# Landing places for single weight pieces, and another order of B and gate panels in a hybrid decoder block

## The chip, the cores and the metric

The kernel runs on the 8 cores of one Trainium2 chip. Each core computes 128 of the 1024 rows of the output on its own; no core waits for another. All cores read all weights. The metric is the device time of the slowest core, in microseconds (us). Before the change it was 427.38 us, the median of 3 runs (427.33 to 427.98).

## What is computed

One decoder layer in float32, for x of 1024 rows and 1024 columns, F = 2816:

```python
x = x + 0.5 * swiglu(rms_norm(x, n1), w_gate1, w_up1, w_down1)      # FFN 1
h = rms_norm(x, mix_norm)
p = h @ w_in                                # columns: B | C | v_c | q | k | v
y_conv = (B * causal_conv3(C * v_c, conv_w)) @ w_conv_out
q, k = rms_norm(q, q_norm), rms_norm(k, k_norm)      # 16 and 2 heads of 64
y_attn = sliding_window_attention(q, k, v, sinks) @ w_attn_out   # window 128
g = sigmoid(h @ w_branch_gate + b_branch_gate)       # two gates of 1024
x = x + (g[0] * y_conv + g[1] * y_attn) @ w_out      # the mixer
x = x + 0.5 * swiglu(rms_norm(x, n2), w_gate2, w_up2, w_down2)      # FFN 2
```

## The kernel before

**Pieces.** All weights come as one stream of 206 pieces of 128 x 1024 float32 (0.52 MB), in the order of their use: FFN 1 is pieces 0 to 65, the queries' panels from QP = 66, keys and values from KV = 74, the plan of the mixer from CONVP = 76 to 115, the convolution's output from YC = 116, attention's output from YA = 124, w_out from OUTP = 132, FFN 2's gate and up from UP2 = 140, its down from DOWN2 = 184 to 205. FFN 1, queries, keys and values are needed for two blocks of 128 rows (the core's own and the one before it, for the window), the rest for one.

**What happens to a piece.** SyncE (SP) transfers it to a place in SBUF. ScalarE (ACT) rounds it (`split_hi`, L652: w_hi), VectorE (DVE) makes what the rounding left (`split_lo`, L952: w_lo), and TensorE (PE) multiplies three terms in its fast form: hi by w_hi (L344), lo by w_hi (L345), hi by w_lo (L348), in `products`. Eight matmuls of 512 columns on w_hi and four on w_lo belong to a piece of FFN 1, four and two to one of FFN 2. w_hi and w_lo lie in rings of RING = 6; `ring_free` makes the split of the piece six splits later wait for PE. ACT splits five pieces ahead of PE's (`split_hi(p + AHEAD)`), DVE four. The pieces of kinds C and v (and half of w_conv_out) are not split but multiplied whole in float32 (L368), straight from where they landed.

**Places.** `raw` has 8 slots, each for a slab of two pieces, moved by one transfer of 128 rows x 8 KB. `raw_slot` deals the slots out in turn: slab s waits until both pieces of slab s - 8 are split (DVE), or multiplied (PE) if they are whole (L306). From slab S_MORE = 70 (piece 140) two more slots lie in `more`, in the memory of g2_hi and g2_lo, once attention has weighed its last group. SP issues in program order, so a wait holds back every later transfer.

**The mixer's plan.** PLAN lists the 40 pieces from CONVP on: eight times a C and a v piece (128 channels of the convolution), and between them the pieces of the two B panels (4 each) and of the four gate panels (4 each). Before: B 0 to 3 at 78 to 81, gate 0 to 3 at 84, 85, 88 and 89, B 4 to 7 at 92 to 95, gates from 98 on. B and gate panels all add up in PSUM bank 7, so the first piece of each panel waits until the one before it is read: `b_rows` (ACT, L828) copies a B panel to `hid`, `turn_b` (PE, L382) transposes it to bank 6, `times_b` (DVE, L1159) multiplies y by it; `gate` (DVE, L1228) reads a gate panel. The very first B piece waits for v_ready, since keys and values were in banks 6 and 7. At certain piece numbers the engines do attention's steps for four groups of heads: PE `scores` (L490), DVE `maximum` (L1179), ACT `exps` (L839), DVE `inverse`, GpSimd `normalize`, PE `turn_probs` (L382), ACT and DVE the probabilities' two parts (L849, L1200), PE `weigh` (L514), ACT and DVE `o_hi_part`, `o_lo_part` (L855, L1208). The keys go through `turn_keys` (PE), `k_hi_part` (ACT, L815) and `k_lo_part` (DVE, L1134). Each engine runs its instructions strictly in the order in which its loop over p wrote them: in ACT's loop of the mixer `split_hi(p + AHEAD)` comes first and `b_rows` after the keys' part; in DVE's `weights(p)` (which is `split_lo(p + AHEAD - 1)`) comes first, and `gate` just before attention's steps.

## Time and profile before

| | us |
|---|---|
| median of 3 runs (lowest, highest) | 427.38 (427.33, 427.98) |
| time of the profiled execution | 427.68 |
| its span on the slowest core, core 1 | 425.9 |
| spans of the eight cores | 425.4, 425.9, 424.9, 423.3, 425.6, 423.9, 424.0, 423.9 |
| PE, DVE, ACT busy on core 1 | 416.3, 311.2, 267.7 |
| granted TensorE clock | 1.0 (0.999 to 1.000 on every core) |

The span runs from a core's first to its last instruction; the device time of the slowest core was 1.8 us longer than its span. Rows of the profile name the engine, the line of the kernel (L652), the operation, and the tiles written and read. "Idle before" is how long the engine had nothing running ahead of that instruction, and behind the arrow stands what ended it. PE's matmuls overlap, and their ends are modelled, so PE counts as busy over short gaps.

### The profile page before, as it was taken

The numbers are of one execution on the slowest core, as the hardware profiler recorded it, in microseconds if no ns is written. First come the engines' busy times: TensorE is split into PE (matmuls) and PEld (weight loads), VectorE is DVE, ScalarE is ACT, GpSimd is POOL, SyncE is SP. The second block draws the span as 40 slices with busy tenths as digits, with TensorE's granted clock in tenths as the row PEclk, the third lists the DMA queues.
The fourth block names the chain that finished last, engine by engine and source line by source line (L and its number), as shares of the span: only waits on it lengthen the run. The fifth ranks groups of instructions, "written<-read, shape, count | busy, mean of one in ns | idle before, by whom it ended". The sixth has DMA issues, their size and how long they took to land.

```text
span 425.9 us, 5687 instructions; the slowest of 8 cores (423.3 to 425.9 us)
## 1 busy us (share of the span) xinstructions
PE 416.3 (98%) x2029; PEld 343.4 (81%) x2029; DVE 311.2 (73%) x439; ACT 267.7 (63%) x387; POOL 8.3 (2%) x9
## 2 busy tenths in 40 slices
PE   8899999999999999999999999999999999999996
PEld 5688888888888888888988888987687888888874
DVE  2768655555555445546798889899899999988875
ACT  3767544454455434536958584688578998777653
POOL 0000000000000000000000101110000000000000
PEclk9999999999999999999999999999999999999999
DMA  7999999766767676585889999899999999999990
GB/s 207 322 329 341 335 338 337 259 174 179 182 185 199 197 199 199 153 227 162 193 233 277 268 296 262 198 312 314 330 310 336 339 326 335 340 325 338 339 320 36
DMA packets 16444, 112.34 MB, mean 264 GB/s; under 512 B 1952, under 2 KB 1952, under 8 KB 3488
## 3 DMA queue, kind: packets, MB, share of 16 engines
q1 hardware_dynamic: 15984, 110.89, 83.4%
q10 hardware_dynamic: 432, 1.08, 1.9%
q8 instruction: 16, 0.26, 0.3%
q14 instruction: 12, 0.10, 0.1%
HBM read 111.44 MB, written 0.52 MB: 263 GB/s over the span
## 4 chain that ended last, share of the span: by engine, by line
PE 69%; DVE 12%; DMA 9%; ACT 6%; issue 3%; SPq 0%; ACTq 0%; DVEq 0%
PE bank L348 21%; PE bank L344 21%; PE bank L345 21%; DMA more<-w_slabs 7%; DVE w_lo L952 6%; PE bank L382 3%; PE bank L368 2%; DMA raw<-w_pieces 2%; ACT w_hi L652 2%; ACT prob L839 1%; DVE prob L1179 1%; DVE y L1152 1%; DVE g_lo L1200 1%; PE bank L514 1%; ACT h L765 0%
## 5 line engine op out<-in xcount | busy, mean ns | idle before, releaser
L952 DVE TENSOR_TENSOR w_lo<-raw,w_hi 128x1024 fp32r<-128x1024 f32 x170 | 205.5, 1237 | 42.8 <-ACT w_hi L652 42.0
L652 ACT ACTIVATE w_hi<-raw 128x1024 fp32r<-128x1024 f32 x166 | 172.1, 1059 | 94.5 <-PE bank L348 77.5
L344 PE MATMUL bank<-w_hi,h 128*128 128x512 f32 (+1 forms) x344 | 135.3, 395 | 3.0 <-DVE h L960 2.0
L345 PE MATMUL bank<-w_hi,h 128*128 128x512 f32 (+1 forms) x344 | 131.9, 385 | 0.0
L348 PE MATMUL bank<-w_lo,h 128*128 128x512 f32 (+1 forms) x344 | 96.6, 386 | 0.0
L344 PEld LDWEIGHTS bank<-w_hi,h 128*128 128x128 f32 x344 | 64.8, 188 | 17.1 <-DVE h L960 3.5
L348 PEld LDWEIGHTS bank<-w_lo,h 128*128 128x128 f32 x344 | 63.5, 188 | 13.9 <-DVE w_lo L952 0.9
L345 PEld LDWEIGHTS bank<-w_hi,h 128*128 128x128 f32 x344 | 64.8, 188 | 11.6
L345 PE MATMUL bank<-w_hi,g_lo 128*128 128x512 f32 x172 | 67.1, 390 | 0.0
L344 PE MATMUL bank<-w_hi,g_hi 128*128 128x512 f32 x164 | 65.1, 397 | 0.5 <-ACT w_hi L652 0.5
L348 PE MATMUL bank<-w_lo,g_hi 128*128 128x512 f32 x164 | 47.3, 391 | 0.1
L345 PEld LDWEIGHTS bank<-w_hi,g_lo 128*128 128x128 f32 x172 | 32.3, 188 | 6.7 <-issue 0.2
L344 PEld LDWEIGHTS bank<-w_hi,g_hi 128*128 128x128 f32 x164 | 30.8, 188 | 7.8 <-ACT w_hi L652 1.4
L348 PEld LDWEIGHTS bank<-w_lo,g_hi 128*128 128x128 f32 x164 | 30.6, 188 | 7.5 <-DVE w_lo L952 1.2
L368 PEld LDWEIGHTS bank<-h,raw 128*128 128x128 f32 x256 | 30.0, 190 | 0.7
L368 PE MATMUL bank<-h,raw 128*128 128x130 f32 x256 | 30.3, 274 | 0.0
L1025 DVE TENSOR_TENSOR g_lo<-bank,g_hi 128x512 fp32r<-128x512 f32 (+1 forms) x22 | 12.2, 556 | 22.6 <-ACT g_hi L689 22.5
L1017 DVE SCALAR_TENSOR_TENSOR hid<-bank,rs,sil 128x256 f32<-128x256 f32 x33 | 14.9, 479 | 13.0 <-ACT sil L682 13.0
L682 ACT ACTIVATE sil<-bank,rs 128x256 f32<-128x256 f32 x33 | 14.4, 471 | 14.5 <-PE bank L348 14.3
L652 ACT ACTIVATE w_hi<-more 128x1024 fp32r<-128x1024 f32 x16 | 16.6, 1057 | 6.3 <-DMA more<-w_slabs 5.1
L952 DVE TENSOR_TENSOR w_lo<-more,w_hi 128x1024 fp32r<-128x1024 f32 x16 | 18.8, 1218 | 1.9 <-ACT w_hi L652 1.9
L382 PE MATMUL bank<-cst,hid 128*128 128x128 f32 x82 | 13.3, 273 | 1.2 <-ACT hid L828 1.2
(119 smaller groups left out, 238.6 us busy)
## 6 DMA issues: line engine op xcount, KB each, us to landing
raw<-w_slabs SPq DMA_DIRECT2D x93, 1024.0 KB, 13.0
more<-w_slabs SPq DMA_DIRECT2D x8, 1024.0 KB, 23.2
raw<-w_pieces SPq DMA_DIRECT2D x3, 768.0 KB, 10.8
x<-x_rows SPq DMA_DIRECT2D x2, 512.0 KB, 19.2
x<-biases ACTq DMA_DIRECT2D x2, 512.0 KB, 8.4
raw<-first SPq DMA_DIRECT2D x2, 384.0 KB, 4.9
out<-x SPq DMA_DIRECT2D x2, 256.0 KB, 4.2
cst<-table SPq DMA_DIRECT2D x1, 256.0 KB, 19.5
```

The lines of the kernel that those rows point to most:

```text
L344: pe.matmul(dst, hi, w_hi[:, slot, cols], start=first, stop=False)
L345: pe.matmul(dst, lo, w_hi[:, slot, cols], start=False, stop=False)
L348: last = pe.matmul(dst, hi, w_lo[:, slot, cols], start=False, stop=stop)
L368: last = pe.matmul(dst, stationary, moving, start=first, stop=stop)
L382: return pe.transpose(dst, src, ident)
L514: last = pe.matmul(bank[:, 4, :], val[:, b, kv * P:(kv + 1) * P], probs[:, PT0 + b * N:PT0 + (b + 1) * N], start=b == 0 and probs is g2_hi ...
L652: nc.scalar.activation(w_hi[:, ring(p), :], raw_piece(p), ACT.Copy).then_inc(hi_made, 1)
L682: nc.scalar.activation(sil[:, c % 2, b * HC:(b + 1) * HC], src, ACT.Silu, scale=rs[:, stage, own:own + 1]).then_inc(silu_done, 1)
L839: nc.scalar.activation(prob[:, i, :], prob[:, i, :], ACT.Exp, bias=shift[:, buf, i:i + 1], scale=qk_rs[:, r:r + 1], accum_out=den[:, buf, ...
L952: nc.vector.tensor_tensor(lo, raw_piece(p), hi, ALU.subtract).then_inc(lo_made, 1)
L1017: nc.vector.scalar_tensor_tensor(out=hid[:, c % 2, b * HC:(b + 1) * HC], in0=src, scalar=rs[:, stage, own:own + 1], in1=sil[:, c % 2, b * ...
L1025: nc.vector.tensor_tensor(lo[:, start:start + w], bank[:, 4 + c % 2, 0:w], hi[:, start:start + w].bitcast(F32), ALU.subtract).then_inc(hid ...
```

## The change

**Places for single pieces.** Each transfer now moves one piece (128 rows x 4 KB), so there are 202 transfers of the stream behind the first four pieces, where there were 101. `landing_places` deals out the places ahead of time, the one that comes free first by the piece numbers in `made_at`. Besides the 16 halves of `raw` there are two places each in `h` (its other row block's half, from CONVP on; for that h's layout is turned so that a row block lies in one stretch), in g_hi and g_lo (their last 1024 columns, from QP on until piece 175, ahead of the eighth chunk of FFN 2), and four in g2_hi and g2_lo (two once the queries of a key head are scored, two once the last group is weighed). `more` is gone. The merged branches go to g_hi and g_lo from column 0 (M0) instead of 2048.

**Both B panels first.** PLAN has B 0 to 7 at 78 to 81, 84, 85, 88 and 89, then the gates from 92 on. B's first panel adds up in bank 5, the second in bank 7. The first B piece waits for rs2_ready, B's fifth for v_ready, and the first gate piece for both B panels read. `turn_b` comes 4 and 7 pieces after `b_rows` in place of 2.

**Banks read ahead of the weights' parts.** In the loops of the mixer, ACT's `b_rows` stands ahead of `split_hi`, and DVE's `gate` ahead of `weights`.

```diff
-_panels = [("B", i) for i in range(4)] + [("gate", i) for i in range(4)] + [("B", i) for i in range(4, 8)]
-_panels += [("gate", i) for i in range(4, 16)]
+_panels = [("B", i) for i in range(8)] + [("gate", i) for i in range(16)]
...
-B_TURN_AT = {p + 2: c for p, c in B_READ_AT.items()}
+B_TURN_AT = {p + (4, 7)[c]: c for p, c in B_READ_AT.items()}
+B_BANKS = (5, 7)
...
+def made_at(p):
+    i = SPLITS_BEFORE[p]
+    return p + 1 if whole(p) else max(p - AHEAD + 2, SPLIT[i - RING] + 2 if i >= RING else 0)
...
+def landing_places():
+    free = [(-1, ("raw", j)) for j in range(4 * HEAD, 2 * RAW)] + [(j // 2 + 1, ("raw", j)) for j in range(4 * HEAD)]
+    free += [(QP, ("g", j)) for j in range(2)] + [(CONVP, ("h", j)) for j in range(2)]
+    free += [(SCORE_Q[j], ("g2", 2 * j + 1)) for j in range(2)] + [(max(WEIGH_AT) + 1, ("g2", 2 * j)) for j in range(2)]
+    places, last = {}, {}
+    for p in range(2 * HEAD, PIECES):
+        at, place = min((f for f in free if f[1][0] != "g" or max(made_at(p), f[0]) <= G_UNTIL), key=lambda f: f[0])
+        free.remove((at, place))
+        places[p] = (place, last.get(place))
+        last[place] = p
+        free.append((made_at(p), place))
+    return places
...
-            for s in range(HEAD, SLABS):
+            for p in range(2 * HEAD, PIECES):
...
                 if before is not None:
-                    for p in (2 * before, 2 * before + 1):
-                        sp.wait_ge(*raw_free(p))
+                    sp.wait_ge(*raw_free(before))
...
-                sp.dma_start(raw_slab(s), slabs[s - HEAD]).then_inc(raw_landed[slot], 16)
+                sp.dma_start(raw_piece(p), pieces[p - 2 * HEAD]).then_inc(raw_landed[place], 16)
...
                     if (kind, i) == ("B", 0):
+                        pe.wait_ge(rs2_ready, 1)
+                    elif (kind, i) == ("B", PPC):
                         pe.wait_ge(v_ready, 1)
-                    elif kind == "gate" and i in (0, PPC):
-                        pe.wait_ge(b_read, 1 + i // PPC)
+                    elif (kind, i) == ("gate", 0):
+                        pe.wait_ge(b_read, 2)
                     elif i % PPC == 0:
                         pe.wait_ge(gate_read, i // PPC)
-                    panel_piece(p, 2 * (i % PPC), [(7, 1)], KT, normed)
+                    panel_piece(p, 2 * (i % PPC), [(B_BANKS[i // PPC] if kind == "B" else 7, 1)], KT, normed)
...
+                if p in B_READ_AT:
+                    b_rows(B_READ_AT[p])
                 split_hi(p + AHEAD)
...
-                if p in B_READ_AT:
-                    b_rows(B_READ_AT[p])
...
+                if p in GATE_AT:
+                    gate(GATE_AT[p])
                 weights(p)
...
-                if p in GATE_AT:
-                    gate(GATE_AT[p])
```

What the queues hold before and after is shown at three places. First ACT, from y's first tap (piece 78 of its loop) to the exponentials of attention's first group. Before (hid is B's copy, k_hi the keys, y the convolution's first tap):

```order
L821 ACTIVATE y<-cv,vec 128x128 [waits u_made]
L652 ACTIVATE w_hi<-raw 128x1024 [waits multiplied,raw_landed4] x2
L815 ACTIVATE k_hi<-bank,vec 64x256 [waits k_turned]
L815 ACTIVATE k_hi<-bank,vec 64x256 x3
L828 ACTIVATE hid<-bank 128x512 [waits multiplied]
L652 ACTIVATE w_hi<-raw 128x1024 [waits multiplied,raw_landed6] x2
```

After:

```order
L852 ACTIVATE y<-cv,vec 128x128 [waits u_made]
L682 ACTIVATE w_hi<-raw 128x1024 [waits multiplied,raw_landed10]
L682 ACTIVATE w_hi<-g_land 128x1024 [waits multiplied,g_landed0]
L859 ACTIVATE hid<-bank 128x512 [waits multiplied]
L846 ACTIVATE k_hi<-bank,vec 64x256 [waits k_turned]
L846 ACTIVATE k_hi<-bank,vec 64x256 x3
L682 ACTIVATE w_hi<-raw 128x1024 [waits multiplied,raw_landed7]
```

B's first copy now stands ahead of the keys' four instructions. Its second copy stood behind the second group's exponentials, and now stands ahead of w_hi of piece 95, before the probabilities of the first group.

Second, PE at the first pieces of the panels: the waits of the first matmul, in the order of the program, with the transposes of B (cst,hid). Before:

```order
L344 MATMUL bank<-w_hi,h 128x512 [waits hi_made,v_ready]
...
L382 MATMUL bank<-cst,hid 128x128 [waits b_read]
...
L344 MATMUL bank<-w_hi,h 128x512 [waits hi_made,b_read]
...
L344 MATMUL bank<-w_hi,h 128x512 [waits hi_made,gate_read]
...
L382 MATMUL bank<-cst,hid 128x128 [waits y_ready,b_read]
```

After:

```order
L373 MATMUL bank<-w_hi,h 128x512 [waits hi_made,rs2_ready]
...
L373 MATMUL bank<-w_hi,h 128x512 [waits hi_made,v_ready]
...
L410 MATMUL bank<-cst,hid 128x128 [waits b_read]
...
L373 MATMUL bank<-w_hi,h 128x512 [waits hi_made,b_read]
...
L410 MATMUL bank<-cst,hid 128x128 [waits y_ready,b_read]
...
L373 MATMUL bank<-w_hi,h 128x512 [waits hi_made,gate_read]
```

The wait for a gate's reading that stood ahead of B 4 (piece 92) is gone, and the one for v_ready has moved from piece 78 to 84.

Third, DVE in the middle of the mixer, at the first gate's reading (sil). Before, it stood between w_lo of pieces 94 and 95:

```order
L952 TENSOR_TENSOR w_lo<-raw,w_hi 128x1024 [waits multiplied,hi_made]
L1228 SCALAR_TENSOR_TENSOR sil<-bank,rs,x 128x512 [waits bias_landed,multiplied]
L952 TENSOR_TENSOR w_lo<-raw,w_hi 128x1024 [waits multiplied,hi_made]
L1145 TENSOR_TENSOR cv<-bank,rs 128x130 [waits multiplied]
```

After, it stands behind attention's second maximum (which ends with esink), between w_lo of pieces 99 and 100:

```order
L1192 TENSOR_TENSOR y<-bank,y 128x512 [waits b_turned]
...
L1221 TENSOR_TENSOR esink<-vec,mx 128x4
L985 TENSOR_TENSOR w_lo<-raw,w_hi 128x1024 [waits multiplied,hi_made]
L1261 SCALAR_TENSOR_TENSOR sil<-bank,rs,x 128x512 [waits bias_landed,multiplied]
L985 TENSOR_TENSOR w_lo<-raw,w_hi 128x1024 [waits multiplied,hi_made]
```

The first gate's reading thus comes three w_lo, a tap, two parts of probabilities, B's product (y) and a maximum later.

## Rows read from the trace of the kernel before

**Rows 1.** Spans and granted clock of cores 1 and 7.

```profile
core 1: 425.9 us, clock 1.000
...
core 7: 423.9 us, clock 1.000
```

**Rows 2.** Stretches of core 1: length, busy us per engine (instructions), PEclk, DMA share, GB/s.

```profile
80.00:195.00 115.00, 115.00 (x524) 95.26 (x523) 60.50 (x64) 52.78 (x65) 0.00 (x0) 1.00 0.67 187
...
214.00:280.00 66.00, 63.83 (x428) 57.58 (x427) 57.80 (x124) 43.73 (x83) 5.68 (x3) 1.00 0.91 258
280.00:300.00 20.00, 19.85 (x98) 15.47 (x97) 18.93 (x35) 16.21 (x28) 1.90 (x1) 1.00 1.00 317
300.00:415.00 115.00, 114.72 (x511) 91.58 (x510) 104.99 (x124) 88.33 (x113) 0.00 (x0) 1.00 0.99 331
```

**Rows 3.** Chain that ended last, from 386 us: start, us, what.

```profile
386.16 29.23 DMA more<-w_slabs
415.41 1.07 ACT w_hi L652
```

**Rows 4.** Waits of ACT, 370 to 420 us: in total, times, longest.

```profile
ACT w_hi L652 <- DMA raw<-w_slabs: 10.9, 12, 1.5
ACT w_hi L652 <- DMA more<-w_slabs: 5.1, 4, 1.7
```

**Rows 5.** PE of core 1 and, last, of core 7, timeline around 390 us: start, us.

```profile
390.07 0.40 PE L344 MATMUL bank<-w_hi,g_hi 128*128 128x512 f32 x1
...
390.05 0.39 PE L344 MATMUL bank<-w_hi,g_hi 128*128 128x512 f32 x1
```

**Rows 6.** PE, timeline of the mixer: its four longest stalls, and piece 81.

```profile
216.67 1.06 PE L368 MATMUL bank<-h,raw 128*128 128x130 f32 x8
218.35 0.50 PE L344 MATMUL bank<-w_hi,h 128*128 128x512 f32 x1 [0.62 <-DVE val L1117]
...
223.47 0.62 PE L348 MATMUL bank<-w_lo,h 128*128 128x512 f32 x2
...
228.28 0.66 PE L382 MATMUL bank<-cst,hid 128*128 128x128 f32 x4 [0.39 <-ACT hid L828]
...
242.40 1.04 PE L382 MATMUL bank<-cst,prob 128*128 128x128 f32 x8
243.84 0.50 PE L344 MATMUL bank<-w_hi,h 128*128 128x512 f32 x1 [0.40 <-DVE sil L1228]
...
255.80 0.66 PE L382 MATMUL bank<-cst,hid 128*128 128x128 f32 x4 [0.77 <-ACT hid L828]
```

**Rows 7.** ACT, timeline from 225 us: the keys, and B's first copy.

```profile
225.69 1.92 ACT L815 ACTIVATE k_hi<-bank,vec 64x256 fp32r<-64x256 f32 x4
227.63 0.60 ACT L828 ACTIVATE hid<-bank 128x512 f32<-128x512 f32 x1
```

**Rows 8.** DVE, timeline: w_lo of piece 81, and the keys' low part.

```profile
221.46 1.23 DVE L952 TENSOR_TENSOR w_lo<-raw,w_hi 128x1024 fp32r<-128x1024 f32 x1
...
227.64 0.98 DVE L1134 SCALAR_TENSOR_TENSOR k_lo<-bank,vec,k_hi 64x256 fp32r<-64x256 f32 x2 [0.47 <-ACT k_hi L815]
```

**Rows 9.** DVE, timeline: gate 0's reading.

```profile
243.04 0.74 DVE L1228 SCALAR_TENSOR_TENSOR sil<-bank,rs,x 128x512 f32<-128x512 f32 x1
```

**Rows 10.** DVE, timeline: where its idle time ends.

```profile
271.62 1.58 DVE L952 TENSOR_TENSOR w_lo<-raw,w_hi 128x1024 fp32r<-128x1024 f32 x1
```

**Rows 11.** DVE, timeline: the last group's probabilities.

```profile
293.05 1.28 DVE L1200 TENSOR_TENSOR g_lo<-bank,g_hi 128x512 fp32r<-128x512 f32 x2
```

**Rows 12.** PE, timeline: last weigh.

```profile
294.38 0.50 PE L514 MATMUL bank<-g_hi,val 128*128 128x512 f32 x1
```

**Rows 13.** Slab transfers issued by SP: duration in ns min/median/max; issue to landing.

```profile
L314 SPq DMA_DIRECT2D raw<-w_slabs x93: 327/328/838, 3.2 to 390.7; - x93
...
DMA to landing us min/median/max: 5.6/13.1/29.2
```

**Rows 14.** DMA share and GB/s while rows of x (4 KB) land.

```profile
19.70:23.60 3.90, 3.90 (x19) 3.24 (x18) 2.62 (x3) 2.26 (x3) 0.00 (x0) 1.00 0.91 301
```

More of the change, by code:

```diff
@@ L157, in block_program @@
         g_lo = sb("g_lo", [P, PART], F32R)
-        O0, M0 = D, 2 * D
-        with nc.sbuf_tensor("more", [P, MORE, 2 * PIECE], F32) as more:
+        O0, M0 = D, 0
+        with nc.sbuf_tensor("g2_land", [P, 2, FT * 2 * P - PART], F32) as g2_land:
             pass
@@ L197, in block_program @@
         half = [slice(0, HD), slice(HD, P)]
-        raw_landed = [sem(f"raw_landed{j}") for j in range(RAW + MORE)]
+        raw_landed = {place: sem(f"{place[0]}_landed{place[1]}") for place in sorted({PLACES[p][0] for p in PLACES})}
         first_landed = [sem(f"first_landed{p}") for p in range(1, 2 * HEAD)]
@@ L236, in landed @@
         def landed(p):
-            s = p // 2
-            if s < HEAD:
+            if p < 2 * HEAD:
                 return first_landed[p - 1], 16
-            slot = raw_slot(s)[0]
-            return raw_landed[slot], 16 * sum(raw_slot(r)[0] == slot for r in range(HEAD, s + 1))
+            place = PLACES[p][0]
+            return raw_landed[place], 16 * sum(PLACES[q][0] == place for q in range(2 * HEAD, p + 1))
         def rounded(p):
@@ L357, in normed @@
             def normed(k, b):
[L358 to L359 removed]
+                return h[:, b, k, 0, :], h[:, b, k, 1, :]
             def tile(base, t, width=P):
@@ L827, in b_rows @@
                     act.wait_ge(b_turned, c)
-                nc.scalar.activation(b_cols, bank[:, 7, :], ACT.Copy).then_inc(b_read, 1)
+                nc.scalar.activation(b_cols, bank[:, B_BANKS[c], :], ACT.Copy).then_inc(b_read, 1)
             def conv_hi():
@@ L1364 @@
     tiles0 = stream[0].reshape(P, 2, N).transpose(1, 0, 2)
-    slabs = np.ascontiguousarray(stream[2 * HEAD:].reshape(-1, 2, P, PIECE).transpose(0, 2, 1, 3)
-                                 .reshape(-1, P, 2 * PIECE))
+    later = np.ascontiguousarray(stream[2 * HEAD:])
     def column(v):
```

81 lines of the change are left out of this document (46 added, 35 removed).

## The prediction, made before the changed kernel ran

> **What bounds the kernel now.** I read the spans, then the busy time by stretches, then who waits for whom, then the timeline where PE stops. PE is busy for 416 of 425.9 us at the full granted clock, so the kernel ends when PE has gone through its matmuls, plus whatever stops it. FFN 1, up to 195 us, has PE without a gap while the DMA engines are at 0.67 of their time and 187 GB/s [rows 2]: nothing of the change can help there, and nothing is near a limit. That leaves two places.
>
> The first is the end. From 280 us on the DMA engines are busy all the time (share 0.99 to 1.00), at 317 and then 331 GB/s, and a piece of 0.524 MB takes 0.524 / 0.331 = 1.58 us [rows 2]. The last slab was issued 29 us before it landed at 415.4, and what follows it is the rest of the kernel [rows 3]. ACT waits for landings for 10.9 + 5.1 = 16 us from 370 us on [rows 4]. It splits pieces several ahead of PE, so most of that is swallowed; what PE loses can be read between cores. Cores 1 and 7 begin FFN 2's down panels at the same time, 390.07 and 390.05 [rows 5], and core 7 ends 425.9 - 423.9 = 2.0 us earlier [rows 1]. **The end costs the slowest core 2.0 us.**
>
> The second is the mixer. PE stands still at four places: the first B piece waits for the values' low part (0.62), both transposes of B wait for ACT's copy (0.39, 0.77), and the fifth B piece for the gate panel's reading (0.40) [rows 6]. Matmuls that don't wait start some 0.16 us before the modelled end of the one ahead, or 0.25 behind the transposes, so the four cost 0.8 + 0.55 + 0.65 + 0.9 = **2.9 us**. Beside them DVE has been full since 271.6 us [rows 10], 18.9 of 20 us and 105.0 of 115 after 280 [rows 2].
>
> **The places.** Before, 16 pieces fit until piece 140, then 20, and a slab waits for the later of its two pieces. After, 18 fit from piece 66, 20 from 76, 22 from about 110, 24 from 120 until 175, then 22, each freed alone. How many pieces are ahead matters only from where the engines turn full, near 280 us. There the queue holds 22 in place of 16, so 6 x 1.58 = 9.5 us of transfer are done earlier. They find room: from 214 to 280 us the stream ran at 258 GB/s [rows 2], 66 x (331 - 258) = 4.8 MB below what it reached later, and 6 pieces are 3.1 MB. The last landing moves from 415.4 to about 406 if the rate holds. To end like core 7 the last slab would have to land 2.0 us earlier, at 413.4; 406 leaves 7 us over. So the whole 2.0 us go on core 1, and what is late next is PE itself, as on core 7. Bounds of this term: 0, if the landings don't move, and 2.0, taking core 7 as having nothing left to lose there.
>
> **Twice as many transfers, half as long.** SP spends 0.33 us on an issue, 0.84 at most [rows 13]; 202 of them are 67 us out of 426, and 0.84 us for a piece is still below the 1.58 that it takes to move. Nothing waits for SP but landings, so this costs nothing; without that cover (an issue above 1.58 us) every piece would pay the difference. The open price is the rate with rows of 4 KB. The nearest row is the landing of x, whose rows are 4 KB: 301 GB/s at share 0.91, which is 331 at full share, the same as the stream of 8 KB rows [rows 14, 2]. I take no loss. The other end is to take the 301 as it stands: 9% less. Above nothing, a gain, I leave out: the engines' packets would be smaller, not fewer.
>
> The Trainium skill (page "DMA: Bandwidth & Descriptors", Bandwidth) has a rule that speaks against this part: batch transfers to 1 MiB or more for 75% of the peak, as each carries a fixed cost. By its fit for one transfer on the GpSimd path, 2.0 us + bytes / 436 GB/s, a piece would take 3.2 us and a slab 4.4, an estimate of 2.0 us more per two pieces if transfers followed one another. The trace speaks for overlap: a slab takes 13.1 us in the median from issue to landing [rows 13] while one lands every 3.2 us [rows 2], so some four are under way at any time.
>
> **B panels first, banks 5 and 7.** I follow PE by its lead over the kernel before.
> - Piece 78 no longer waits for v_ready (DVE), and bank 5 is read early: lead 0.8. Piece 81's w_lo ends at 221.46 + 1.23 = 222.69, independent of PE, and PE's last two matmuls of it started at 223.47 [rows 8, 6]: with the lead 222.67, so all of the 0.8 is kept, with nothing over.
> - ACT now copies B (0.60) ahead of the keys' four instructions (1.92), where it did so behind them [rows 7]. The keys' low part on DVE, 227.64 to 228.62 [rows 8], ends 0.6 later, at 229.2. PE used to transpose B there first, and came to it 0.55 ahead of 228.28 [rows 6], at 227.7; now it comes there at 226.9, goes straight through piece 84, six matmuls of 115 / 511 = 0.225 us [rows 2] or 1.4 us with the change of form, and is at `scores`, which needs the keys' low part, at 228.4: **a new wait of about 0.8**. All of the plan is queued behind it on PE. The stall at B's first transpose (0.55) is gone. Lead at piece 86: 0.8 + 0.55 - 0.8, about 0.6.
> - Piece 92 is a gate piece, no longer waits for a gate's reading (0.65), and finds B's second copy made, since ACT makes it when piece 89 is done. Lead 1.2.
> - B's second transpose has its copy long made (0.9). Lead 2.1 at piece 98. This piece now waits for the first gate's reading, which DVE makes (0.74 [rows 9]) behind its second maximum and a w_lo (1.23 [rows 8]). PE meanwhile has a C and a v piece and B's transposes, which I judge to cover it; if not, PE waits for what is over, 1 us at most.
> - DVE sets what is kept. Its instructions are the same; the first gate's reading comes off its path ahead of piece 95 (0.65 after overlap [rows 9]), and ACT's copy of B (0.60 [rows 7]) off the path behind the second group's exponentials. So it reaches 271.6 about 1.3 us earlier [rows 10], and from there to the last probabilities at 293.05 + 1.28 [rows 11] it had no gap. PE's last `weigh` waits for exactly these and started at 294.38 [rows 12]: it will start 1.3 earlier, and PE, 2.1 ahead, **waits 0.8 there**. From the weigh on the lead is 1.3 for good, since pieces of YA and FFN 2 then keep DVE and PE in the same distance as before.
>
> This term is 1.3 us; its bounds are 0 (DVE doesn't move, or loses to the later reading what it gains) and 2.9 (all stalls go and DVE keeps up).
>
> **Reading banks ahead of the weights' parts.** ACT's copy may now hold back w_hi of the piece five ahead, and DVE's reading w_lo of the one four ahead, until PE is done with the panel. Five pieces are at least 5 x 1.35 us of PE's work, the copy 0.6: hidden. The new layout of h, the merged branches' new columns and 16 more semaphores change no operation's size: nothing.
>
> **Sum.** 2.0 + 1.3 = 3.3 us off the profiled execution's 427.68, which gives 424.4; that execution stood 0.3 above the median of its runs, so the forecast is **424.1 us**. By the skill's rule taken at its word, the sum would hold nothing of the 2.0 and the end would be later by far.
>
> **The rivals.**
> - *The mixer gives nothing, the end gives 2.0*: 425.4. For it: DVE is full in the second half, and the keys' part is late. Against it: DVE has 0.47 us of idle ahead of the keys [rows 8], and its two reliefs are plain moves off its path.
> - *All four stalls go and DVE keeps up*: 427.4 - 2.0 - 2.9 = 422.5. Against it: the weigh hangs on DVE [rows 11, 12].
> - *The end isn't helped, the mixer is*: if the rate of 4 KB rows is 3 to 7% lower, the 135 us from 280 to 415 grow by 4 to 9 us and eat most of the 9.5; about 426.1.
> - *The change doesn't do what it says*: places free later than `made_at` has them, SP's order holds the queue back and both terms vanish: 427.4.
> - *Slower, by the rate of the transfers.* One mechanism: the stream from 280 us on, with rows of 4 KB at 301 in place of 331 GB/s [rows 14]. The 135 us become 148, the last landing moves by + 13.5 - 9.5 = 4 us, nothing of the mixer's lead is kept, and the time is 431. It decides from a loss of 9.5 / 135 = 7% on. Against it: 331 at full share in the same row. The skill's rule named above is of this kind.
>
> **How the numbers follow.** Chances: forecast 0.50, mixer nothing 0.16, all stalls 0.10, end not helped 0.10, nothing 0.06, slower 0.08. The range runs from 422.5, the case of all stalls, to 426.3, which takes in the end not helped; beyond it lie nothing and slower, 0.14, and small misses at the lower end. A measurement of this kernel can tell some 0.2% (0.9 us) from no change: faster by more, below 426.5, is 0.86; within it 0.06; slower 0.08.
>
> **What would show it.** In the profile after: the DMA share near 1.0 already before 280 us, and below it from 405 us on; no wait of ACT for landings after 370 us (16 before), the last landing at 404 to 408; spans of all cores within 1 us of each other. In the mixer PE starts piece 78 at 217.5, waits some 0.8 at `scores` for k_lo and some 0.8 to 1 at the last weigh for DVE, and no more at B's transposes or piece 92. Wrong is the prediction if the rate from 300 us on is below 320 GB/s, if ACT still waits for DMA at the end, or if PE's stalls in the mixer sum to as much as before.

## The result, and the profile after

The changed kernel takes **424.46 us**, median of 6 runs (424.23 to 425.79), beside 427.75 for the kernel before in the same comparison (427.33 to 428.58). The ratio is 0.9934, with a 95% interval of 0.9917 to 0.995: 3.3 us less in the medians, 2.1 to 3.5 us by the interval. The profiled execution took 424.35 us, 3.3 below the 427.68 of the one before. Executions in which one die was granted a lower clock are left out of every ratio in this document. Core 3 is now the slowest, and the rows are its rows unless another core is named.

Spans of the eight cores, against 425.9 and 423.9 in [rows 1]:

```profile
core 1: 421.9 us, clock 1.000
...
core 3: 422.6 us, clock 1.000
...
core 7: 422.3 us, clock 1.000
```

All eight (421.9 to 422.6) are within 0.7 us of each other, where they were 2.6 apart. The stretches of [rows 2] (length, busy us per engine with instructions, PEclk, DMA share, GB/s):

```profile
80.00:195.00 115.00, 115.00 (x524) 95.28 (x523) 60.66 (x64) 52.79 (x65) 0.00 (x0) 1.00 0.67 194
214.00:280.00 66.00, 65.41 (x442) 59.11 (x441) 58.96 (x129) 43.90 (x83) 5.68 (x3) 1.00 1.00 301
280.00:300.00 20.00, 19.18 (x88) 14.30 (x87) 18.57 (x32) 17.22 (x28) 1.89 (x1) 1.00 1.01 331
300.00:415.00 115.00, 114.99 (x520) 93.30 (x519) 108.80 (x126) 93.07 (x115) 0.00 (x0) 1.00 0.89 290
```

FFN 1 is as it was. From 214 to 280 us the stream now runs at 301 GB/s, where it had 258, and from 300 us on its mean share is 0.89, since it is done early: the last packet of the weights ends at 402 to 406 us on every core. ACT, from 370 to 420 us (in total, times, longest), has no wait for a landing left, where [rows 4] had 16 us:

```profile
ACT w_hi L682 <- PE bank L377: 6.8, 23, 0.3
ACT sil L713 <- PE bank L377: 0.9, 4, 0.2
```

In the mixer the waits of PE's weight loads, 210 to 300 us, and PE's two remaining stalls in its timeline are:

```profile
PEld bank L542 <- DVE g_lo L1233: 1.2, 1, 1.2
PEld bank L518 <- issue: 1.0, 1, 1.0
```

```profile
217.65 0.47 PE L373 MATMUL bank<-w_hi,h 128*128 128x512 f32 x1
...
229.40 0.36 PE L518 MATMUL bank<-k_hi,g_hi 128*128 128x256 f32 x1 [0.59 <-DVE k_lo L1167]
...
293.15 0.50 PE L542 MATMUL bank<-g_hi,val 128*128 128x512 f32 x1 [0.81 <-DVE g_lo L1233]
```

The four stalls of [rows 6] are gone, and the two new ones stand where the prediction put them: at `scores`, which waits for the keys' low part, and at the last `weigh`, which waits for DVE. ACT and DVE around the keys, to hold against [rows 7] and [rows 8]:

```profile
225.85 0.60 ACT L859 ACTIVATE hid<-bank 128x512 f32<-128x512 f32 x1
226.34 1.90 ACT L846 ACTIVATE k_hi<-bank,vec 64x256 fp32r<-64x256 f32 x4
```

```profile
228.27 0.98 DVE L1167 SCALAR_TENSOR_TENSOR k_lo<-bank,vec,k_hi 64x256 fp32r<-64x256 f32 x2 [0.95 <-ACT k_hi L846]
...
270.22 1.58 DVE L985 TENSOR_TENSOR w_lo<-raw,w_hi 128x1024 fp32r<-128x1024 f32 x1
```

DVE's own wait for the keys doubled (0.47 to 0.95), as the copy of B went ahead of them, and it comes to its last full stretch at 270.22, 1.4 us before the 271.62 of [rows 10].

**Three stretches.** Four starts in PE's timeline split a run into parts that can be compared between kernels: the first matmul of piece 8, of piece 66 (the queries), of piece 132 (w_out), and of piece 205 (the last). Here they are for core 3 after, and then for core 1 before:

```profile
31.46 0.47 PE L373 MATMUL bank<-w_hi,h 128*128 128x512 f32 x1 [0.42 <-ACT w_hi L682]
...
195.52 0.39 PE L373 MATMUL bank<-w_hi,h 128*128 128x512 f32 x1
...
313.81 0.39 PE L373 MATMUL bank<-w_hi,g_hi 128*128 128x512 f32 x1
...
417.67 0.39 PE L373 MATMUL bank<-w_hi,g_hi 128*128 128x512 f32 x1
```

```profile
31.35 0.39 PE L344 MATMUL bank<-w_hi,h 128*128 128x512 f32 x1
...
195.35 0.39 PE L344 MATMUL bank<-w_hi,h 128*128 128x512 f32 x1
...
315.04 0.39 PE L344 MATMUL bank<-w_hi,g_hi 128*128 128x512 f32 x1
...
421.11 0.39 PE L344 MATMUL bank<-w_hi,g_hi 128*128 128x512 f32 x1
```

The mixer takes 313.81 - 195.52 = 118.29 us, and took 119.69: 1.4 less. The end takes 417.67 - 313.81 = 103.86, and took 106.07: 2.2 less. From piece 8 to 66 it is 164.0 to 164.1 in every undisturbed run of this study, and 4.7 to 5.0 us follow piece 205. So 1.4 + 2.2, less 0.1 for the later start, 0.06 ahead of the queries and 0.1 behind piece 205, are the 3.3 us.

### The profile page after: what moved, and what is told of

Its sections match the earlier page's. It is cut to its first block, busy times and chain, and to the rows that moved or that the text cites. A ratio compares the mean times of both kernels' runs of the same rounds, so it can differ in the third digit from the quotient of the medians.

```text
span 422.6 us, 5702 instructions; the slowest of 8 cores (421.9 to 422.6 us)
## 1 busy us (share of the span) xinstructions
PE 415.0 (98%) x2029; PEld 343.8 (81%) x2029; DVE 310.8 (74%) x439; ACT 269.8 (64%) x387; POOL 8.3 (2%) x9
## 4 chain that ended last, share of the span: by engine, by line
PE 87%; DMA 5%; DVE 4%; ACT 2%; issue 1%; SPq 1%; ACTq 0%; DVEq 0%
PE bank L373 25%; PE bank L377 25%; PE bank L374 25%; PE bank L396 7%; DMA x<-x_rows 5%; PE bank L410 4%; DVE w_lo L985 2%; PE bank L542 1%; ACT w_hi L682 1%; SPq L343 1%; PE bank L518 1%; PE bank L519 0%; ACT k_hi L846 0%; SPq L322 0%; DVE prob L1212 0%
## 5 line engine op out<-in xcount | busy, mean ns | idle before, releaser
L985 DVE TENSOR_TENSOR w_lo<-raw,w_hi 128x1024 fp32r<-128x1024 f32 x156 | 190.2, 1239 | 38.3 <-ACT w_hi L682 36.6
L682 ACT ACTIVATE w_hi<-raw 128x1024 fp32r<-128x1024 f32 x152 | 159.7, 1061 | 85.8 <-PE bank L377 82.2
L373 PEld LDWEIGHTS bank<-w_hi,h 128*128 128x128 f32 x344 | 64.9, 189 | 15.2 <-DVE h L993 2.1
L377 PEld LDWEIGHTS bank<-w_lo,g_hi 128*128 128x128 f32 x164 | 30.8, 188 | 6.5
L373 PEld LDWEIGHTS bank<-w_hi,g_hi 128*128 128x128 f32 x164 | 30.8, 188 | 6.4 <-issue 0.2
L985 DVE TENSOR_TENSOR w_lo<-g_land,w_hi 128x1024 fp32r<-128x1024 f32 x21 | 25.2, 1221 | 0.3
L396 PE MATMUL bank<-h,raw 128*128 128x130 f32 x208 | 24.7, 274 | 0.0
L396 PEld LDWEIGHTS bank<-h,raw 128*128 128x128 f32 x208 | 24.3, 190 | 0.4
L682 ACT ACTIVATE w_hi<-g_land 128x1024 fp32r<-128x1024 f32 x21 | 22.0, 1057 | 2.7 <-PE bank L377 2.7
## 6 DMA issues: line engine op xcount, KB each, us to landing
g_land<-w_slabs SPq DMA_DIRECT2D x24, 512.0 KB, 13.2
```

The costliest lines, as they stand in the source:

```text
L373: pe.matmul(dst, hi, w_hi[:, slot, cols], start=first, stop=False)
L377: last = pe.matmul(dst, hi, w_lo[:, slot, cols], start=False, stop=stop)
L396: last = pe.matmul(dst, stationary, moving, start=first, stop=stop)
L682: nc.scalar.activation(w_hi[:, ring(p), :], raw_piece(p), ACT.Copy).then_inc(hi_made, 1)
L985: nc.vector.tensor_tensor(lo, raw_piece(p), hi, ALU.subtract).then_inc(lo_made, 1)
```

## The experiments

The kernels ran in three further comparisons: the first four on chip B, the next four on chip C, the last four on chip D. Chip A is that of the result. Each is compared with the kernel before in its own comparison. (C and D bear the same chip number and lie 13 minutes apart, so they may be one chip; A's number isn't known. The letters stand for comparisons.) The three stretches, lowest and highest of the eight cores, in us:

| kernel, chip | start of piece 8 | pieces 66 to 132 | pieces 132 to 205 |
|---|---|---|---|
| before, A | 31.0 to 31.4 | 119.63 to 119.72 | 103.85 to 106.07 |
| after, A | 30.6 to 31.5 | 118.26 to 118.36 | 103.81 to 103.90 |
| places alone, B | 30.3 to 31.3 | 119.65 to 119.74 | 103.81 to 103.89 |
| mixer alone, B | 30.2 to 30.8 | 118.24 to 118.35 | 103.84 to 104.09 |
| after with 16 to 20 places, B | 29.9 to 31.5 | 118.25 to 118.35 | 103.84 to 103.89 |
| after with rows of 2 KB, B | 30.3 to 32.5 | 118.29 to 118.39 | 103.83 to 103.91 |
| before, C | 30.6 to 31.4 | 119.61 to 119.73 | 103.88 to 106.04 |
| after, C | 30.8 to 32.7 | 118.27 to 118.31 | 103.81 to 103.88 |
| mixer alone, slowed stream, C | 30.7 to 32.0 | 118.27 to 118.32 | 116.0 to 119.1 |
| after, slowed stream, C | 30.5 to 33.4 | 118.25 to 118.33 | 106.9 to 109.2 |

### The two halves of the change apart

**Places alone.** The changed kernel with PLAN, B's bank, the turns of B and the order of ACT's and DVE's loops as before:

```diff
-_panels = [("B", i) for i in range(8)] + [("gate", i) for i in range(16)]
+_panels = [("B", i) for i in range(4)] + [("gate", i) for i in range(4)] + [("B", i) for i in range(4, 8)]
+_panels += [("gate", i) for i in range(4, 16)]
```

> The changed kernel's places for single pieces, with the old plan (B and gate panels interleaved, all in bank 7) and the old order on ACT and DVE. Theory (two independent terms, the end 2.0 us and the mixer 1.3 us): the end's term alone, so 2.0 us below the kernel before, ratio 0.995; PE's four stalls of the mixer stay (B's transposes, piece 78, piece 92), ACT waits for no landing after 370 us, and no core ends more than 1 us before another. Rival (the gain is the mixer's, the places only shift landings): within 0.5 us of the kernel before.

Measured: 425.57 us (13 runs), before 425.23 (29 runs), ratio 1.0009 (0.9994 to 1.0024). **No gain**, against the 0.995 expected. Note the kernel before: 425.23 on this chip, 2.2 us less than on chip A. The places did what they should with the stream, as 214 to 280 us and the four old stalls of PE show:

```profile
214.00:280.00 66.00, 63.86 (x428) 57.56 (x427) 57.76 (x124) 43.75 (x83) 5.69 (x3) 1.00 0.97 301
...
300.00:415.00 115.00, 114.98 (x517) 92.84 (x516) 109.72 (x128) 94.35 (x117) 0.00 (x0) 1.00 0.88 290
```

```profile
218.40 0.50 PE L373 MATMUL bank<-w_hi,h 128*128 128x512 f32 x1 [0.60 <-DVE val L1148]
228.34 0.66 PE L410 MATMUL bank<-cst,hid 128*128 128x128 f32 x4 [0.36 <-ACT hid L857]
243.91 0.50 PE L373 MATMUL bank<-w_hi,h 128*128 128x512 f32 x1 [0.41 <-DVE sil L1259]
255.89 0.66 PE L410 MATMUL bank<-cst,hid 128*128 128x128 f32 x4 [0.77 <-ACT hid L857]
```

Its end takes 103.9 on every core. The fastest core of the kernel before had that already on chip A (103.85). On this chip the kernel before wasn't traced; by its time, and the spans of its cores (422.4 to 424.4 us in the fast executions), all of them have it or nearly.

**The mixer alone.** The kernel before with the other half of the diff; slabs and places as they were.

> The kernel before, with the changed plan, banks 5 and 7 and the banks read ahead of the weights' parts, but with its slabs of two pieces and its 16, then 20 places. Theory: PE comes out of the mixer 1.3 us earlier, but the stream sets the end of the slowest cores, and it is full from 280 us on; its start can move only by as much as the splits do, under 1.3 us. So cores that the stream does not hold (3, 5, 6, 7) end 1.3 us earlier and the slowest gains less, 0 to 1.3: ratio 0.997 to 1.000, ACT's wait for landings after 370 us grows from 16 us by some. Rival (terms add): 1.3 us on every core, ratio 0.997, and ACT's waits for landings as before.

Measured: 423.67 us (11 runs), ratio 0.9967 (0.9958 to 0.9977), which is 1.4 us (1.0 to 1.8). The mixer's stretch is shorter by the same 1.4. ACT still waits for landings from 370 us on, 10.4 us in all on core 4:

```profile
ACT w_hi L655 <- DMA raw<-w_slabs: 7.5, 8, 1.4
ACT w_hi L655 <- DMA more<-w_slabs: 2.9, 4, 1.1
```

At most 0.2 us of it reaches PE (core 3, 104.09 in the table; the others have 103.8 to 103.9). A wait of ACT for landings thus doesn't by itself say that the end is held up.

### How fine the transfers are

**16 to 20 places.** The changed kernel without the places in h and g, with all four in g2 from the last weigh on:

```diff
-    free += [(QP, ("g", j)) for j in range(2)] + [(CONVP, ("h", j)) for j in range(2)]
-    free += [(SCORE_Q[j], ("g2", 2 * j + 1)) for j in range(2)] + [(max(WEIGH_AT) + 1, ("g2", 2 * j)) for j in range(2)]
+    free += [(max(WEIGH_AT) + 1, ("g2", j)) for j in range(4)]
```

> The changed kernel with only the places of before: the 16 halves of raw, and the four of g2 from the last weigh on (none in h, g_hi, g_lo, none in g2 earlier); transfers stay single pieces of 4 KB rows. Theory (the number of places ahead at 280 us is what frees the end, the finer grain is worth half a slab): the last landing comes about 8 us later than with all places, near 411 to 413 us, ACT waits for landings again after 370 us, and the time is 0.5 to 2 us above the changed kernel, ratio 0.996 to 0.999 of before. Rival (the finer grain does it): as the changed kernel, ratio 0.993.

Measured: 423.95 us (6 runs), ratio 0.9972 (0.9961 to 0.9983). ACT has no wait for landings after 370 us, though the places are as many as before. Transfers of one piece, each place freed alone, suffice for that; the stream then reaches 276 GB/s from 214 to 280 us, on the slowest core. The last packet of weights ends at 407.9 to 410.2 us, earlier than the 411 to 413 of the theory. With slabs (the mixer alone) it is 410.3 to 413.2 on this chip, with all places (places alone, old plan) 400.1 to 403.8. In the means that is 3.0 us for the finer grain and 7.3 for the further places. On this chip neither is needed, so the run can't tell which of them freed the end on chip A. The changed kernel itself wasn't run on chip B, so its distance from this one and from the next isn't known.

**Rows of 2 KB.** Each piece as two transfers of half its columns:

```diff
-                sp.dma_start(raw_piece(p), pieces[p - 2 * HEAD]).then_inc(raw_landed[place], 16)
+                for i in range(2):
+                    sp.dma_start(raw_piece(p)[:, i * N:(i + 1) * N],
+                                 pieces[p - 2 * HEAD][:, i * N:(i + 1) * N]).then_inc(raw_landed[place], 16)
```

> The changed kernel with every piece moved by two transfers of 128 x 512 (rows of 2 KB), both counted on the place's semaphore; nothing else changes. It measures the disputed price, the rate of the stream by the length of its rows. Theory (row length costs a little: 331 GB/s with 8 KB, 325 with 4 KB): 310 to 320 GB/s with 2 KB, the last landing 3 to 6 us later than 404, still ahead of PE, so the time is within 0.5 us of the changed kernel. Rival (the length of a transfer sets the rate): below 300 GB/s, the last landing beyond 413 us, the time 3 us or more above the changed kernel, and slower than before.

Measured: 424.36 us (10 runs), ratio 0.9986 (0.9976 to 0.9995). The stream is slower once its engines are full, 305 GB/s where rows of 4 KB had 331 in the same stretch on chip A and 330 on this one:

```profile
280.00:300.00 20.00, 19.18 (x91) 14.69 (x90) 18.87 (x35) 16.28 (x28) 1.89 (x1) 1.00 0.99 305
300.00:415.00 115.00, 114.98 (x517) 92.90 (x516) 109.59 (x127) 94.14 (x117) 0.00 (x0) 1.00 0.95 298
```

The end still takes 103.9: the places swallow the loss. In the traced execution (425.4 us, above the median) what is over against the mixer alone is at the start, where three cores begin piece 8 after 31.9 us (below).

### Chip C: the two kernels again, and a stream made late

**The kernel before**, for its trace on this chip.

> The kernel before, unchanged, profiled on the chip of this comparison, since the time before differs between chips (427.4 to 427.8 us where the result was taken, 425.2 where the first experiments ran). My theory: places bring nothing where no core's end is held by landings. Then, if the time is near 425.2 us, the last landing is at 413 us or earlier on every core, the spans of all cores lie within 1 us of each other at about 423.5, and PE has no wait behind 380 us; ACT may still wait for landings for about 10 us, as in the kernel with the mixer's change alone. The rival, that the end holds PE by the same 2 us here too and the places lose it elsewhere, expects PE's start of the last pieces 2 us later than with places. If the time is near 427.5, the last landing is at 415 us on the slowest cores.

Measured: 427.02 us for this execution, 427.25 the median (15 runs). As on chip A: cores 1, 3, 4, 6 and 7 span 423.5 to 424.3 us, cores 0, 2 and 5 up to 425.2, and the end stretch follows the last packet of weights: 414.8 us and 103.88 on core 1, 415.4 and 103.99 on core 7, 416.5 and 105.13 on core 0, 416.9 and 106.04 on core 5. Counted from PE's start of piece 132, which differs between cores, this is sharp. Last packets 99.9 and 100.4 us behind that start give an end of 103.88 and 103.99 (cores 1 and 7), 101.6 gives 105.13, and 102.4 gives 106.04 (cores 0 and 5). With slabs the last piece thus starts some 3.6 us behind the last packet as soon as that comes later than about 100.3, and before that the landing costs nothing. Chip A's cores lie on the same line (core 1: 102.5 and 106.07).

**The changed kernel.**

> The changed kernel, unchanged, on the same chip. If the worth of the places depends on how late the stream's last landing is here, the ratio to before is 0.9965 to 0.997 on a chip whose kernel before takes 425.2 us (the mixer's 1.3 us alone: about 423.8), and 0.992 to 0.993 on one where it takes 427.6. The prediction's own step (2.0 us at the end on any chip) expects 0.992 on both.

Measured: 425.16 us (6 runs), ratio 0.9948 (0.9936 to 0.9961), 2.1 us in the medians. Seven cores span 421.7 to 422.1; **core 0 takes 423.9**. Its mixer and end are as on the others, but it starts piece 8 at 32.70 where they start at 30.8 to 31.2. ACT's timeline there, first core 0:

```profile
23.26 1.06 ACT L696 ACTIVATE prob<-x 128x1024 f32<-128x1024 f32 x1
...
27.15 1.06 ACT L696 ACTIVATE prob<-x 128x1024 f32<-128x1024 f32 x1 [2.74 <-DMA x<-x_rows]
```

and SP's queue, whose first two rows of the kernel before stand below it (start, us):

```profile
3.23 2.67 SPq L343 DMA_DIRECT2D raw<-w_slabs  x4
5.94 1.35 SPq L326 DMA_DIRECT2D x<-x_rows  x2
```

```profile
3.24 1.55 SPq L314 DMA_DIRECT2D raw<-w_slabs  x2
4.84 1.56 SPq L300 DMA_DIRECT2D x<-x_rows  x2
```

The sum of squares of x's second block waits 2.74 us for its landing. Both blocks are issued behind the same weights, but these are now four transfers and not two, so they go out 1.1 us later. Over the eight cores ACT waits 0.5 to 2.7 us for these rows, on chip A 1.1 to 2.0, and in the kernel before nothing to 0.5. With waits of 1.1 to 2.0 us in all, the cores of chip A start piece 8 at 30.6 to 31.5 us, about as before the change (31.0 to 31.4). With 2.7 us core 0 here starts it 1.5 to 1.9 us later than the others:

```profile
32.70 0.47 PE L373 MATMUL bank<-w_hi,h 128*128 128x512 f32 x1 [1.67 <-ACT w_hi L682]
```

This is a **wait that the change lengthens**, and in this execution it makes core 0 the slowest, by 1.8 us of span. What it costs in the median isn't known: the other five executions weren't traced, another core ends late in some of them, and in the fastest (424.10 us) none does (421.9 to 422.3).

**A stream made late.** Two kernels with the same extra bytes: 2.1 MB more in SP's queue behind slabs 76 and 84 (pieces 152, 153, 168 and 169), to a spare place in device memory. One has the mixer's change with slabs and the old places:

```diff
+        again = nc.dram_tensor("again", (2, P, 2 * PIECE), F32, kind="Internal").ap()
...
                 sp.dma_start(raw_slab(s), slabs[s - HEAD]).then_inc(raw_landed[slot], 16)
+                if s in TWICE:
+                    sp.dma_start(again[TWICE[s]], slabs[s - HEAD]).then_inc(passed, 16)
```

> The kernel before with the mixer's change alone (slabs and 16 to 20 places as before), and with two more transfers of 1.05 MB each in SP's queue, behind slabs 76 and 84, from weights to a spare place in device memory: nothing that the kernel computes uses them. Each takes the DMA engines about 3.2 us at 331 GB/s, 6.3 together, more if writing to device memory is slower. The stream is full there, so with these few places the last landing moves from about 413 to 419 us and PE stands still for about 5 us more: some 429 us against 423.7 without the two transfers. Rival (landings are not what ends the kernel): 423.7 to 424.2.

The other is the whole changed kernel, with the same bytes behind the same pieces:

> The changed kernel with the same extra bytes behind the same pieces (four transfers of 0.52 MB to a spare place in device memory, unused). With 22 places the last landing is at 403 to 406 us and moves to about 410 to 412, still ahead of need: 423.7 to 424.3 us, at most 0.5 more than the changed kernel without them, while the few places lose about 5. Rival: places do not hold what the queue has ahead, and this kernel loses the same 5 us: 429.

Measured: **438.94** (5 runs, ratio 1.0298, 1.026 to 1.0336) and **428.38 us** (8 runs, ratio 1.0032, 1.0019 to 1.0046). The bytes cost more than worked out ahead. In the mean of the eight cores the last packet of weights ends at 426.9 us with slabs, against 411.8 without the extra (on chip B), and at 419.1 with the new places against 403.6: some 15 us later, and not 6.3. (With slabs the two chips differ: the kernel without the extra bytes was not traced on chip C, where the stream of the kernels before and after ends later than on B, so the 15.2 may hold some 2 us of chip.) Of this, slabs pass on 13.2 to PE in the mean (end stretch 117.1 against 103.9) and 15.2 on core 6, the new places 3.8 in the mean and 5.3 on core 2. PE's longest stalls with slabs, core 6, and the stretches around and behind the longest (clock in the third column from the right):

```profile
348.75 0.44 PE L391 MATMUL bank<-cst,hid 128*128 128x128 f32 x2 [1.26 <-DVE hid L1028]
...
376.43 0.50 PE L353 MATMUL bank<-w_hi,h 128*128 128x512 f32 x1 [3.42 <-ACT w_hi L663]
```

```profile
370.00:380.00 10.00, 5.58 (x20) 3.56 (x18) 3.87 (x6) 4.21 (x6) 0.00 (x0) 0.85 0.98 332
380.00:400.00 20.00, 19.30 (x81) 15.49 (x81) 16.74 (x20) 14.35 (x19) 0.00 (x0) 0.91 1.01 331
```

The new kernel takes up 13.2 - 3.8 = 9.4 us (15.2 - 5.3 = 9.9 on the cores with the longest ends) of a delay that the old one hands on; the medians say 10.6. That it nearly equals the prediction's 6 more places at 1.58 us each, 9.5, is chance, since the two kernels differ in grain as well as in places. In the means the last packet lands 7.8 us earlier. Besides, the last piece starts 3.3 to 3.8 us behind it with slabs and 2.2 to 2.6 with single pieces, as with slabs both pieces of the last slab are still to be split and multiplied: 1.2 us more. (The remaining half us is PE's later start in the new kernel: on cores 4 and 5 it begins piece 8 at 33.1 and 33.4.) Around and behind the stall of 3.42 us the granted clock has a mean of 0.85 and 0.91 of the full 2.4 GHz, so part of the time was at 1.2. The last piece still starts as far behind the last packet as at full clock. So at the end the landing sets the time; whether the slower stretch made places come free later isn't known. That places and grain together hold off a late stream is shown by this pair; how much is due to either is not.

### The order inside the mixer

All four of these ran on chip D, which granted one die 0.88 of the clock and the other 0.93 to 0.97 in the traced executions, whatever the kernel (before: 460.8 us). Their whole times (460.4, 461.5, 460.2 and 460.5 us) tell nothing of the order, and only stretches in which core 0 had its full clock are read.

**Keys ahead of B's copy on ACT:**

```diff
-                if p in B_READ_AT:
-                    b_rows(B_READ_AT[p])
+                if p in B_READ_AT and B_READ_AT[p]:
+                    b_rows(1)
                 split_hi(p + AHEAD)
...
                     k_hi_part()
+                    b_rows(0)
```

> The changed kernel, with one thing undone: ACT's first copy of B stands again behind the keys' four instructions (its second copy stays ahead of w_hi). My theory: the keys' low part comes 0.6 us earlier, PE's wait at the first scores (0.8 us in my forecast, 1.0 in the trace after) falls to about 0.4, and PE's lead from piece 86 on is 0.6 larger; but DVE's last probabilities set what is kept at the last weigh, where PE then waits 0.6 longer. So the time is that of the changed kernel, or up to 0.3 us less, as DVE gets through the keys 0.6 earlier. Rival (PE's own stalls add up): 0.6 less, 0.9985 times the changed kernel.

Core 0's clock is 1.00 from 215 to 235 us. ACT, and then PE's piece 84 and first scores:

```profile
224.48 1.92 ACT L846 ACTIVATE k_hi<-bank,vec 64x256 fp32r<-64x256 f32 x4
226.42 0.60 ACT L859 ACTIVATE hid<-bank 128x512 f32<-128x512 f32 x1
```

```profile
225.82 0.48 PE L373 MATMUL bank<-w_hi,h 128*128 128x512 f32 x1
...
227.56 0.35 PE L518 MATMUL bank<-k_hi,g_hi 128*128 128x256 f32 x1
```

From piece 84 to the scores PE takes 1.74 us; in the changed kernel's trace of core 0 it is 226.72 to 228.95, 2.23. The wait falls from 1.0 to 0.5, as expected, and PE is 0.5 ahead from there on. Whether the last weigh gives that back can't be told here, as the clock had fallen by then.

**Gate panels read behind the weights again:**

```diff
-                if p in GATE_AT:
-                    gate(GATE_AT[p])
                 weights(p)
...
+                if p in GATE_AT:
+                    gate(GATE_AT[p])
                 attention(p)
```

> The changed kernel, with one thing undone: DVE's reading of the gate panels stands again behind the weights' low part, just before attention's steps. Each reading ends 1.25 us later. In the trace after, the first gate's reading ends at 252.9 us and the piece that waits for it starts at 254.3, so PE would wait for none or a few tenths of it: my theory expects no difference (within 0.3 us of the changed kernel). Rival (the order of bank reading and weights is part of the mixer's gain): 0.5 to 1.2 us slower.

Core 0 has its full clock from 242 to 282 us. PE's transposes of the first group's probabilities, B's second transpose, and those of the second group start at 243.10, 253.13 and 258.12, in the changed kernel at 241.71, 251.74 and 256.72: 1.39, 1.39 and 1.40 later, so between them nothing is lost, and PE has no stall up to 280 us. But this run had a spell of lower clock just ahead (0.88 from 220 to 240 us): PE starts the queries 0.6 us earlier than in the changed kernel and is 1.4 later at 243, so DVE has about 2.0 us more room than it would have at full clock. In the changed kernel, core 3, the first gate's reading ends 1.4 us ahead of the piece that waits for it, and the edit takes 1.25 of this away. So it is likely that the order of reading and weights gives nothing here, but not shown. The fourth panel's reading comes later, and was not seen at full clock.

**The mixer alone again, and the fourth gate panel read behind the last probabilities:**

> The kernel before with the mixer's change alone (both B panels first, banks 5 and 7, banks read ahead of the weights' parts), slabs and places as before, once more, on this chip. My theory: the mixer's term is set inside a core, so it is 1.3 us on any chip, if the end lets it through. On a chip where the kernel before takes about 425.2 us the ratio is 0.9967 again. Where it takes 427.3 or more, the last slab lands at 415 us whatever PE does before, so the end takes back a part: between nothing kept (0.9995) and all kept (0.9967), with the likeliest at half, 0.998. Rival (the two parts add up, 1.3 and 2.0): 0.9967 there as well.

> As the kernel with the keys first again, and besides DVE reads the fourth gate panel (0.74 us) behind the last group's probabilities, not ahead of w_lo of piece 120, with the sigmoid one piece later. If DVE's chain to the last probabilities is what keeps PE's lead from being kept whole, this gives 0.7 us more than the kernel with the keys first alone: 0.7 to 1.0 us (0.002) below the changed kernel, and a wait at the last weigh of at most 0.4. Rival (the last weigh isn't what decides, or the merged branches wait for the later reading): no difference from the changed kernel, or up to 0.7 slower.

The first has its full clock on core 0 up to 294 us: PE starts the queries at 194.40 and the piece behind the last weigh at 293.06, 98.66 us, where core 1 of the kernel before takes 195.35 to 295.42, 100.07. That is the mixer's 1.4 us in one more comparison. What its expectation asked, how much of this the end keeps where the stream is late, can't be read from it. Of the second, which was to shorten the wait at the last weigh, nothing can be read, since its clock is 0.92 there. No version was shown to beat the changed kernel; this one is the candidate that stays untried.

## Why the prediction was right, and where it was not

424.1 was forecast and 424.46 measured, inside 422.5 to 426.3. The mixer's term was worked out step by step and came out so; the end's term has the right cause, but that it adds up in full on top of the mixer's was taken for granted and not shown since.

- **The mixer, 1.3 us: right.** 1.4 on every core of chips A, B and C, whatever the places. The forecast by leads, on core 7, whose start is the same before and after: piece 78 0.8 (measured 0.82), 86 0.6 (0.36), 92 1.2 (0.98), 98 2.1 (1.98), and behind the last weigh 1.3 (1.31). Piece 86 missed since the wait at `scores` was 1.0 and not 0.8; the two tenths stay missing at 92, and don't matter, as DVE's last probabilities set what is kept. Reading the gate late cost PE nothing, as judged.
- **The end, 2.0 us: right in its mechanism on chips A and C, and its size belongs to the execution.** Core 1 gained 2.2, as core 7, taken as having nothing to lose, still lost 0.2 (104.04 against 103.85), and the others gained from 2.2 down to nothing. On chip B, where the kernel before is 2.2 us faster, places brought nothing at all. The prediction read 2.0 from two cores of one execution, and gave the term as if it held everywhere.
- **The last landing was misread.** 415.4 us is the landing of the last slab but one [rows 3]: one more was issued at 390.66, and ACT took it up at 417.92:

```profile
415.41 2.01 ACT L652 ACTIVATE w_hi<-more 128x1024 fp32r<-128x1024 f32 x2 [1.73 <-DMA more<-w_slabs]
417.92 2.01 ACT L652 ACTIVATE w_hi<-raw 128x1024 fp32r<-128x1024 f32 x2 [0.49 <-DMA raw<-w_slabs]
```

 So the last packet moved, in the mean of the cores, from 416.1 to 403.8, 12.3 us and not 9.5. The prediction had counted places only, and grain has a part in it: a slab waits for the later of two pieces, and 16 to 20 places with single pieces end at 408.8 in the mean, with slabs at 411.8 (both on chip B). The margin was so large that the misreading did no harm: on chip A the latest last packet is 92.4 us behind the start of piece 132, and by the slowed kernel's distance it would cost something from 101.6 on. An estimate from this, and from the 2.2 us by which chip B's landings are earlier, is that 16 to 20 places with single pieces (96.4 at most on B) would have been enough on chip A too.
- **The rate, no loss taken: nearly.** From 300 to 390 us slabs run at 333 GB/s on core 5, pieces of 4 KB rows at 323 on core 0 (the slowest cores of chip C):

```profile
300.00:390.00 90.00, 89.99 (x407) 72.36 (x406) 84.54 (x103) 71.44 (x95) 0.00 (x0) 1.00 1.00 333
```

```profile
300.00:390.00 90.00, 89.98 (x406) 72.21 (x405) 86.38 (x106) 75.43 (x98) 0.00 (x0) 1.00 1.00 323
```

 Different cores differ by as much, so the means of the eight are the better measure: 330.6 and 326.0 on chip A, 332.0 and 325.5 on chip C, 336.2 (the mixer alone) and 332.1 (places alone) on chip B. That is 1 to 2% less, below the 7% from which the end would have been lost. The Trainium skill's rule (page "DMA: Bandwidth & Descriptors", Bandwidth) asks for at least 1 MiB to a transfer. This case's traces agree with its sign: halving from 1.05 to 0.52 MB cost 1 to 2%. Of the 2.0 us more per two pieces that the prediction estimated for transfers one after another, 0.05 is left with up to 14 transfers under way (1.05 MB at 326 and at 331 GB/s).
- **"Nothing waits for SP but landings, so this costs nothing": this step failed.** SP's issues are also ahead of x's rows, for which ACT waits at the start. It was covered on chip A, where before and after start piece 8 alike, and cost core 0 of chip C 1.5 to 1.9 us in the traced execution. It may be one reason why the gain there is 2.1 and not 3.3. Nor did the issues keep to 0.33 us: the 202 took 131 us in all and not 67, 15 of them more than 1.58. The end didn't pay for these, as the DMA engines' share stayed at 1.00 from 300 to 390 us.
- **The rivals.** Mixer nothing, all stalls gone, and slower by the rate are refuted by the stretches above. "The end not helped" came true on chip B, by another cause than the one given: nothing was left to help. Chip B's stream is faster by 1.3 to 2% in the rates above, and with all places its last packet ends at 401.5 us in the mean where chips A and C have 403.8 and 403.6; this fits a kernel before that is 2.2 us faster, but that one was not traced there, and why the stream is faster is open.
- **Open: whether the two terms add up.** The mixer alone was not measured at full clock on a chip whose end is late. By chip C's traces it brings the stream forward too: by 300 us 73.6 MB of weights had landed in the mean of the cores with it and slabs (and the extra bytes still to come), 73.0 in the kernel before, 0.6 MB or 1.9 us of transfer. PE comes 1.4 us earlier as well, so an estimate by the distances above is that on chip A the mixer's change alone would take 0.5 us off the end of core 1, and leave 1.7 for the places.

## What to carry to other kernels

Split a run at a few fixed points of the bound engine and compare the stretches core by core: that separates a gain inside a core, which is the same everywhere, from one that hangs on how late a shared stream is, which changes from core to core and chip to chip. Take a deeper queue and finer transfers as insurance: they bring the last landing forward, which is worth something when the stream is late and nothing when it isn't. When transfers are cut smaller, look at what else stands behind them in the same queue, at the start above all, and issue that first.

## What the runs showed of the hardware

- An issue on SP is not always 0.33 us. With slabs it had at most 0.84 on core 1 [rows 13], 1.7 on any core of chips A and C. Now single issues take up to 4.4 us on core 3, most of the long ones from 8 to 53 and from 359 to 384 us, when many transfers are under way:

```profile
L343 SPq DMA_DIRECT2D raw<-w_slabs x168: 327/328/4413, 3.2 to 383.3; - x168
...
DMA to landing us min/median/max: 3.6/10.9/21.2
```

- From 300 to 390 us, with the engines full, rows of 8 and 4 KB run at 332 and 325.5 GB/s in the mean of the cores (chip C), and on chip B rows of 8, 4 and 2 KB at 336, 332 and 315.
- A copy of 2.1 MB from device memory to device memory, in the midst of the stream, delayed it by some 15 us (15.6 for the changed kernel, on one chip), 0.14 MB per us, or 2.4 times the 6.3 us that the same bytes take on the way to SBUF.
- The same kernel took 425.2 us on chip B and 427.25 and 427.75 in the comparisons C and A, all at full clock, and 460.8 in D, where the granted clock was below 1 on every core.
